# Stick-breaking attention: suffix sums as two rounded one-pass matmuls on a hi/lo split made by VectorE and POOL

## What was changed

The masked softplus is no longer kept as one fp32 tile. VectorE writes its rounded high part (`sp_H`, masked on the way). POOL masks the unrounded softplus in place and subtracts the high part from it (`sp_L`). Each of the two fp32 sum matmuls (384 and 128 columns) becomes two rounded ones, one on the high and one on the low part, against rounded constants, which POOL copies once in an earlier stage. The parts have two buffers each, in space of `proj` that is free by then. The rest of the diff replaces two semaphores of later stages by steps of POOL's own chain, which makes room for the new ones.

```diff
-        neg_upper = sb("neg_upper", [P, P], ctx=first)
-        neg_ones = sb("neg_ones", [P, P], ctx=first)
+        neg_upper_r = sb("neg_upper_r", [P, P], F32R, ctx=first)
+        neg_ones_r = sb("neg_ones_r", [P, P], F32R, ctx=first)
...
+                pool_chain.step(pool, pool.tensor_copy(neg_upper_r[:, :], neg_upper[:, :]))
+                pool_chain.step(pool, pool.tensor_copy(neg_ones_r[:, :], neg_ones[:, :]))
...
+        N_PARTS = 2
+        sp_H, sp_L = (nc.alloc_sbuf_tensor_at(n, [P, N_PARTS, NH_G, C3], F32R, offset=at_proj + at * 512 * 4)
+                      for n, at in (("softplus_hi", QK_AT + 5), ("softplus_lo", 5)))
+        part_of = lambda v, g: v[:, g % N_PARTS, :, :]
...
                 def r(g):
                     pe.wait_ge(spm_ready, g + 1)
                     for j in range(NH_G):
-                        b, m = banks_of(g) + j, of(sp_m, g)[:, j, :]
-                        pe.matmul(psum[:, b, 0:C3], neg_upper[:, :], m, start=False, stop=True,
-                                  skip_group_check=True)
-                        mm = pe.matmul(psum[:, b, P:T], neg_ones[:, :], m[:, T:C3], start=False, stop=True,
-                                       skip_group_check=True)
+                        b = banks_of(g) + j
+                        for part in (sp_H, sp_L):
+                            m = part_of(part, g)[:, j, :]
+                            pe.matmul(psum[:, b, 0:C3], neg_upper_r[:, :], m, start=False, stop=True,
+                                      skip_group_check=True)
+                            mm = pe.matmul(psum[:, b, P:T], neg_ones_r[:, :], m[:, T:C3], start=False, stop=True,
+                                           skip_group_check=True)
                     mm.then_inc(r_done, 1)
...
                     if g >= N_SETS:
-                        act.wait_ge(spm_ready, g - N_SETS + 1)
+                        act.wait_ge(spu_ready, g - N_SETS + 1)
...
+            @block.gpsimd
+            def _(pool):
+                for g in range(NGRP):
+                    pool.wait_ge(sph_ready, g + 1)
+                    if g >= N_PARTS:
+                        pool.wait_ge(r_done, g - N_PARTS + 1)
+                    m = of(sp_m, g)
+                    pool_chain.step(pool, pool.tensor_tensor(
+                        m, m, strict[:, :].unsqueeze(1).to_broadcast([P, NH_G, C3]), ALU.mult))
+                    pool.tensor_tensor(part_of(sp_L, g), m, part_of(sp_H, g).bitcast(F32),
+                                       ALU.subtract).then_inc(spm_ready, 1)
...
                 def soft(g):
                     dve.wait_ge(l_ready, g + 1)
                     m = of(sp_m, g)
                     if g >= N_SETS:
-                        dve.wait_ge(r_done, g - N_SETS + 1)
-                    dve_chain.step(dve, dve.scalar_tensor_tensor(
-                        out=m, in0=scores_of(g), scalar=0.0, in1=of(za, g), op0=ALU.max, op1=ALU.add))
-                    dve.tensor_tensor(m, m, strict[:, :].unsqueeze(1).to_broadcast([P, NH_G, C3]),
-                                      ALU.mult).then_inc(spm_ready, 1)
+                        dve.wait_ge(spm_ready, g - N_SETS + 1)
+                    dve.scalar_tensor_tensor(out=m, in0=scores_of(g), scalar=0.0, in1=of(za, g), op0=ALU.max,
+                                             op1=ALU.add).then_inc(spu_ready, 1)
+                    dve.wait_ge(spu_ready, g + 1)
+                    if g >= N_PARTS:
+                        dve.wait_ge(r_done, g - N_PARTS + 1)
+                    dve.tensor_tensor(part_of(sp_H, g), m, strict[:, :].unsqueeze(1).to_broadcast([P, NH_G, C3]),
+                                      ALU.mult).then_inc(sph_ready, 1)
```

More of the change, by code:

```diff
@@ L340, in build @@
         n_win = N_WIN_TURNED + N_WIN_NATURAL
+        at_proj = nc.sbuf_base
         proj = sb("proj", [P, n_win + N_GATES, 512], ctx=first)
@@ L359, in build @@
         strict_add = sb("strict_add", [P, 3 * P], ctx=first)
-        neg_upper = sb("neg_upper", [P, P], ctx=first)
-        neg_ones = sb("neg_ones", [P, P], ctx=first)
+        neg_upper_r = sb("neg_upper_r", [P, P], F32R, ctx=first)
+        neg_ones_r = sb("neg_ones_r", [P, P], F32R, ctx=first)
         hg = ExitStack()
+        neg_upper = sb("neg_upper", [P, P], ctx=hg)
+        neg_ones = sb("neg_ones", [P, P], ctx=hg)
         lbl = sb("lbl", [P, 2, KD], ctx=hg)
@@ L712, in build @@
         of = lambda v, g: v[:, g % N_SETS, :, :]
-        z_done, l_ready, spm_ready, r_done, w_ready, a_ready, so_done, so_out = (
-            sem(n) for n in ("sb_z_done", "sb_log_ready", "sb_softplus_ready", "sb_logw_done", "sb_logw_ready",
+        N_PARTS = 2
+        sp_H, sp_L = (nc.alloc_sbuf_tensor_at(n, [P, N_PARTS, NH_G, C3], F32R, offset=at_proj + at * 512 * 4)
+                      for n, at in (("softplus_hi", QK_AT + 5), ("softplus_lo", 5)))
+        part_of = lambda v, g: v[:, g % N_PARTS, :, :]
+        z_done, l_ready, spu_ready, sph_ready, spm_ready, r_done, w_ready, a_ready, so_done, so_out = (
+            sem(n) for n in ("sb_z_done", "sb_log_ready", "sb_softplus_ready", "sb_softplus_rounded", "sb_softplus_split", "sb_logw_done", "sb_logw_ready",
                              "sb_weights_ready", "sb_o_done", "sb_o_out"))
@@ L1198, in build @@
         B_ = {n: sem("win2_" + n) for n in ("small_landed", "large_landed", "line_done", "line_ready", "line_stored",
-                                            "bias_landed", "masked_row")}
+                                            "bias_landed")}
         N_SMALL2 = 9
@@ L1229, in _ @@
                 pool.dma_start(gla_vec[:, :], ins["gla_vec"]).then_inc(B_["small_landed"], 16)
-                pool.memset(relx[BUCKETS:BUCKETS + 1, :], MASKED).then_inc(B_["masked_row"], 1)
+                pool_chain.step(pool, pool.memset(relx[BUCKETS:BUCKETS + 1, :], MASKED))
+                state["masked_row"] = pool_chain.n
                 for t in range(NT):
@@ L1256, in _ @@
                 pe.wait_ge(B_["small_landed"], 16 * N_SMALL2)
-                pe.wait_ge(B_["masked_row"], 1)
+                pe.wait_ge(pool_chain.sem, state["masked_row"])
                 pe.matmul(psum[0:NH, 7, 0:LINE], relx[:, :], buckets[:, :], start=True,
@@ L1831, in build @@
         R_ = {n: sem("peer_" + n) for n in (
-            "scored", "iota_ready", "exp_in", "exp_out",
+            "scored", "exp_in", "exp_out",
             "experts_ready", "hn_ready", "hi_ready", "spread", "dotted", "gelu_ready",
@@ L1842, in _ @@
             def _(pool):
-                pool.iota(iota[:, :], pattern=[[1, PTOP]], base=0, channel_multiplier=0,
-                          allow_small_or_imprecise_dtypes=True).then_inc(R_["iota_ready"], 1)
+                pool_chain.step(pool, pool.iota(iota[:, :], pattern=[[1, PTOP]], base=0, channel_multiplier=0,
+                                                allow_small_or_imprecise_dtypes=True))
+                state["iota_ready"] = pool_chain.n
                 pool_chain.step(pool, pool.memset(weights[:, :, :], 0.0))
@@ L1921, in _ @@
                 dve_chain.step(dve, dve.tensor_copy(ab_f[:, :, :, :], ab_u[:, :, :, :]))
-                dve.wait_ge(R_["iota_ready"], 1)
+                dve.wait_ge(pool_chain.sem, state["iota_ready"])
                 index_of = idx_f[:, :, :].rearrange("p (h c) k -> p c h k", c=2)
```

## What the kernel has to compute

```python
for blk in range(2):                                  # query blocks of 128
    z = q[block] @ k[:end].T / 8
    mask = kpos < qpos                                # strictly causal
    log_keep = where(mask, log_sigmoid(-z), 0.0)      # minus softplus(z)
    log_w = log_sigmoid(z) + reverse_cumsum(log_keep) - log_keep
    a = where(mask, exp(log_w), 0.0)
    out = a @ v[:end]
```

## Where the time went without the edit

| What | Before |
|---|---|
| median time (lowest to highest of 3) | 857.78 us (857.4 to 858.09) |
| profiled execution: span of its slowest core (its only time) | 869.7 us |
| spans of the eight cores in it | 855.9 to 869.7 us |
| TensorE matmul busy, share of the span | 772.8 us, 89% |
| VectorE busy | 426.7 us, 49% |
| ScalarE busy | 343.5 us, 39% |
| POOL busy | 77.5 us, 9% |

### Its profile

The page is one execution under the profiler, slowest core; times in us unless marked ns, Lnnn a source line. Parts: engine busy times, 40 slices in busy tenths (PEclk is TensorE's granted clock), DMA queues, the critical chain, the costliest instruction groups (busy, mean ns, idle before and its releaser), DMA issues. The chain is left out here.

```text
span 869.7 us, 13477 instructions; the slowest of 8 cores (855.9 to 869.7 us)
## 1 busy us (share of the span) xinstructions
PE 772.8 (89%) x5908; PEld 669.7 (77%) x5908; DVE 426.7 (49%) x551; ACT 343.5 (39%) x399; POOL 77.5 (9%) x109
## 2 busy tenths in 40 slices
PE   7999999999899999989999999999988886147775
PEld 7999999979788899989999998878966563012221
DVE  2345776564465566445556563344334212734443
ACT  4346565334788863443334333334335211000000
POOL 2200023000000000010000000003100000153310
PEclk9999998999899999998999899999985898555555
DMA  6455455412233354436667655546674796099995
GB/s 196 148 192 194 154 188 186 152 52 94 68 127 98 108 183 148 149 109 235 212 224 226 199 205 185 172 176 179 237 225 151 229 343 204 9 316 345 344 339 198
DMA packets 24057, 163.05 MB, mean 187 GB/s; under 512 B 3261, under 2 KB 3813, under 8 KB 4672
## 3 DMA queue, kind: packets, MB, share of 16 engines
q1 hardware_dynamic: 18240, 124.90, 42.9%
q0 software_dynamic: 5744, 37.30, 12.7%
q10 hardware_dynamic: 16, 0.01, 0.0%
HBM read 162.06 MB, written 0.14 MB: 186 GB/s over the span
## 5 line engine op out<-in xcount | busy, mean ns | idle before, releaser
L137 DVE TENSOR_TENSOR wL<-ring,wH 128x2048 fp32r<-128x2048 f32 x88 | 201.7, 2292 | 177.8 <-ACT wH L129 177.7
L141 PE MATMUL psum<-inH,wH 128*128 128x256 f32 x856 | 249.0, 291 | 2.3 <-PEq L721 0.8
L142 PE MATMUL psum<-inL,wH 128*128 128x256 f32 x856 | 247.2, 289 | 0.0
L143 PE MATMUL psum<-inH,wL 128*128 128x256 f32 x856 | 247.0, 289 | 0.0
L129 ACT ACTIVATE wH<-ring 128x2048 fp32r<-128x2048 f32 x88 | 167.9, 1908 | 69.6 <-PE psum L143 60.1
L141 PEld LDWEIGHTS psum<-inH,wH 128*128 128x128 f32 x856 | 170.4, 199 | 4.5 <-issue 3.1
L143 PEld LDWEIGHTS psum<-inH,wL 128*128 128x128 f32 x856 | 170.5, 199 | 0.0
L142 PEld LDWEIGHTS psum<-inL,wH 128*128 128x128 f32 x856 | 170.5, 199 | 0.0
L141 PE MATMUL psum<-wH,inH 128*128 128x256 f32 x368 | 105.5, 287 | 0.8 <-PEq L846 0.4
L143 PE MATMUL psum<-wH,inL 128*128 128x256 f32 x368 | 105.0, 285 | 0.0
L142 PE MATMUL psum<-wL,inH 128*128 128x256 f32 x368 | 104.9, 285 | 0.0
(11 more groups left out here) (417 smaller groups left out, 931.0 us busy)
## 6 DMA issues: line engine op xcount, KB each, us to landing
ring<-in_w_stream SPq DMA_DIRECT2D x88, 1024.0 KB, 5.8
own_ring<-in_w_own SPq DMA_DIRECT2D x20, 1024.0 KB, 13.1
ring<-in_w_own SPq DMA_DIRECT2D x6, 1024.0 KB, 10.8
x<-in_w_own SPq DMA_DIRECT2D x3, 1024.0 KB, 9.1
w<-in_cmp_w POOLq DMA_DIRECT2D x2, 1024.0 KB, 15.6
x<-in_x SPq DMA_DIRECT2D x2, 512.0 KB, 4.6
mem<-in_mem POOLq DMA_DIRECT2D x2, 512.0 KB, 8.5
subk<-in_subkeys SPq DMA_DIRECT2D x1, 512.0 KB, 21.5
```

The costliest lines, as they stand in the source:

```text
L137: dve.tensor_tensor(wL[:, slot, :], ring[:, slot, :], wH[:, slot, :].bitcast(F32), ALU.subtract).then_inc(split_ready, 1)
L141: pe.matmul(out_, lhs[0], rhs[0], start=start, stop=False)
L142: pe.matmul(out_, lhs[0], rhs[1], start=False, stop=False)
L143: return pe.matmul(out_, lhs[1], rhs[0], start=False, stop=stop)
```

## Expected

It took the group period as the mean of POOL-lengthened chain and TensorE round, 9.25 us. Plus 2.6 us first-group wait, minus 0.7 to 1 over eight groups, plus about 1 for order and clock: about 2.7 us later, 860.5 us (855 to 867).

## Timing with the edit

Change in run time: +1.9%.

The changed kernel is slower: it takes 875.65 us (874.69 to 876.1 in three executions), against about 858.4 us before. The ratio over the executions is 1.0186, with a 95% interval of 1.013 to 1.0242, so that it is slower is clear of the noise, and whether by more than 2% is not.

A forecast was written before the change was run, and what follows sets the result against it.

The forecast's parts named there:

- the chain: Stick-breaking stage, scores to suffix sums: mask end at 5.96 us plus 3.8 us for two POOL passes, about 9.9 us.
- The price of a POOL pass: New POOL passes over 128x768 before the sums: 1.9 us each, between bounds of 0.7 us (memset) and 3.0 us (tensor_scalar).
- The period: Time per group of two heads in the stick-breaking stage: about the mean of chain and TensorE round, 9.25 us.
- The first group: Start of the stick-breaking stage, no slack to hide POOL in: TensorE waits about 2.6 us before its sums.
- The falling clock: During the first group's wait the clock perhaps falls; disturbed order and clock together add about 1 us.
- The saving on TensorE: Suffix sums, 1.75 us a group: halved wide passes save about 0.65 us, 128-column sums between nothing and 0.2 us more.
- The other side: Stick-breaking stage: POOL passes of 1.2 us fit the slack, period about 8.7 us, kernel about 854 us; faster 0.2.

## Review

### Why the prediction failed

The forecast let POOL's two new passes lengthen the way from the scores to the suffix sums, with TensorE waiting in the first group. The direction was right, slower, and so was the place; the size was not: 2.7 us were forecast and 16 to 17 us measured, and 875.65 us lies outside the range of 855 to 867 us.

The main cause of the outcome is that POOL's passes and VectorE's passes over two SBUF tiles shut each other out, and that the result of the lengthened passes stands right ahead of the suffix sums. With the collisions taken away (VectorE's subtraction for the slabs' low parts cut to 16 of 2048 columns, POOL's work and all waits the same) the stage fell from 97.4 to 85.7 us on average, from 16.2 to 4.5 us above its 81.2 us of before: about 12 of the 16 us; the kernel took 861.2 us in a single execution, close to the 860.5 us of the forecast, so what the forecast lacked is in the main the collisions. The other 4.5 us came with POOL's passes at their own length in the chain, the clock behind the first wait included, and nearly all of them in the first group: on one core its output was copied 20.49 us after the stage's start instead of 16.80, and the whole stage was 3.7 us longer there. In the kernel before the same cut changed nothing (858.0 us, ratio 1.0009, 0.9986 to 1.0031).

- **The price of a POOL pass** was forecast as 1.9 us from two bounds, 0.7 and 3.0 us. Alone it is 1.80 to 1.86 us, so the estimate was good, in part by luck: the two rows were of other operations and left a factor of four open. The Trainium skill, "GPSIMD Engine Reference", section "Elementwise — side-by-side cycle accounting", has 4497 ns for a pass with two fp32 inputs over 2048 columns; scaled to 768 that is an estimate of 1.69 us, a little under this trace.
- **The step that failed** was to add that price to the chain, 3.8 us for both passes, as if POOL worked beside VectorE undisturbed. VectorE's subtraction for a slab's low part, 2.29 us, falls into just that stretch: a POOL pass that met it took 3.73 to 3.95 us on one core, the subtraction itself up to 3.96 us. The trace before showed that subtraction in the stretch that the new passes were to fill (at 234.31 us, 0.08 us ahead of the first mask's end), and the forecast did not ask whether both may run at once. The Trainium skill, "VectorE: DVE Perf Modes", section "Two Vector instructions with no wait between them", says that an instruction with two SBUF inputs reads one of them through an interface shared with GpSimd; the runs agree: 16 columns that take 0.17 us alone took 1.82 us beside a POOL pass, while VectorE passes with an operand in PSUM kept their 0.95 to 0.96 us.
- **The period**: the forecast took the mean of the chain (9.9 us; its own terms, 5.96 and 3.8, make 9.76) and of TensorE's round (8.6 us) and came to 9.25 us, nearly the 9.35 us of before. Without collisions the output copies of the first seven groups came 9.28 us apart on average (20.49 to 76.16 us after the stage's start on one core), against 9.34 us before, so the number held; that a period is such a mean was not tested by itself. With the collisions they came 10.38 us apart (23.19 to 85.44 us), about 1.1 us a group that the forecast had at nothing.
- **The first group** was to wait 2.6 us. It waited 4.8 to 6.3 us, since POOL's very first pass, the mask, met a subtraction that had begun 0.16 us earlier, and took 3.79 us. Without collisions it waited 2.8 to 4.3 us. The falling clock, which the forecast named as a possibility and put together with disturbed order at about 1 us, came: TensorE ran at 1.2 GHz after that wait (granted clock on one core 0.73 of full speed from 231 to 240 us and 0.90 in the next 10 us, against 0.86 to 1.00 and 1.00 on the eight cores before the change).
- **The saving on TensorE** was put a little too high. The sums of a group went from 1.75 to 1.20 us, 0.55 us, for a forecast of 0.65 to 0.85 us. From start to start the four wide matmuls take 0.96 us where two took 1.39 us before, 0.43 us less for the 0.65 us forecast; the narrow ones bring 0.12 us.
- **The other side**, POOL passes of 1.2 us and 854 us in all, did not come about. A shorter way to the sums did not bring it either: with both passes on VectorE, 0.96 us each and no POOL at all, the kernel took 859.8 us, 1.002 of before. The groups came 9.06 us apart there, so only 0.28 of the 0.55 us a group came through, and the first group gave that back, with its output copied 1.4 us or more later. ScalarE, busy 9.51 of 10 us, is the likely reason for the 9.06 us, but VectorE's longer work for each group was not told apart from it.

What stays open: the stretches of half clock were not taken away by a run of their own. In the changed kernel four cores show the stage at 98.3 to 100.4 us and four at 95.4 to 95.7 us. All four longer ones have stretches of 10 us at a granted clock of 0.66 to 0.83 behind the first groups, but so have two of the shorter ones, and the part that they cost was not isolated. The share of the collisions rests on one profiled execution of each kernel and one time, 861.2 us; averaged over the six cores of highest mean clock in each profile, the stage takes 96.6 us with the collisions and 85.9 us without, which makes it 10.7 of 15.4 us. A version that keeps the slab subtraction whole and orders it so that it meets no POOL pass was not tried.

### What to carry to other kernels

Idle POOL time is not free time: before moving a pass over SBUF tiles to POOL, look at what VectorE does in that stretch, and count a VectorE pass with both operands in SBUF as added to POOL's, not as beside it. When a result moves to a slower engine, work out the slack per group and apart from it that of the first group, which has nothing to hide behind. And before shortening the busiest engine, see how close the next ones are: here, even without POOL, only half of the saving on TensorE came through.

### What the runs showed of the hardware

- POOL and VectorE exclude each other for whole instructions, in both orders: a POOL pass of 1.8 us became 3.7 to 4.0 us when a VectorE pass of 2.29 us had started first, and a VectorE pass of 0.17 us became 1.82 us when POOL had. This held for plain fp32 passes over two SBUF tiles; VectorE passes with one operand in PSUM ran beside POOL unchanged, in 0.95 to 0.96 us.
- A rounded matmul with 128 columns, of which the trace before had none, is short: at 2.4 GHz the next matmul began 0.06 us after it (249.16 to 249.22 us), and a pair of 384 and 128 columns took 0.28 to 0.34 us.
